# Layer 1's turns of a normed tile, one by one between other work

### What does this kernel compute?

```python
for i in range(DEPTH):
    ...
    h = modulate(rms_norm(x, norm_gains[i, 0]), sh_m, sc_m)
    if i % N_MIXERS == 0:
        h = short_conv_mixer(h, conv_w_in[j], conv_w[j], conv_w_out[j])
    else:
        h = chunked_rel_attention(h, attn_w_qkv[j], attn_rel_bias[j], attn_w_out[j])
    x = x + g_m[:, None, :] * rms_norm(h, norm_gains[i, 1])
    h = modulate(rms_norm(x, norm_gains[i, 2]), sh_f, sc_f)
    h = swiglu(h, ffn_w_gate_up[i], ffn_w_down[i])
    x = x + g_f[:, None, :] * rms_norm(h, norm_gains[i, 3])
```

### What was edited?

Two things in `attn_items`. The four turns of the next attention tile (`turns`) stood together ahead of `second`, the half rows of the down product and their posts; now they are put into `second` with one full row of 22 matmuls (two half rows) between them. The four turns of an ffn1 tile stood together behind the projections k, q, v of the next tile, ahead of its heads; now those of tiles 1, 2 and 3 stand at the head of `beside` of the next tile (`waiting`), so each falls into one of the first four steps of its heads. The turns of ffn1's last tile stay where they were, and so do those beside the heads of tile 1, where `second` is empty.

```diff
--- before.py
+++ after.py
@@ -155,7 +155,12 @@
             nxt = ("attn", t + 1)
             prenorm = [(x, nxt, b) for b in range(NB) for x in ("sq", "xn")]
             turns = [("tr", nxt, i) for i in range(4)]
-        beside = first[:24] + prenorm + first[24:] + turns + second
+        for i, turn in enumerate(turns):
+            second.insert(3 * i, turn)
+        waiting = [("tr", ("ffn1", t - 1), i) for i in range(4)] if t > 1 else []
+        beside = waiting + first[:24] + prenorm + first[24:] + second
+        if t == 1:
+            beside = prenorm + turns
         o += heads_items(t, beside)
         st, ff = ("attn", t), ("ffn1", t)
         tail = [("sq", ff, 0), ("xn", ff, 0), ("sq", ff, 1), ("xn", ff, 1), ("sq", ff, 2), ("xn", ff, 2), ("sq", ff, 3), ("xn", ff, 3)]
@@ -164,7 +169,7 @@
         after = kvq_items(t + 1, "kqv") if t + 1 < N_TILES else []
         for i in range(max(len(after), len(tail))):
             o += after[i:i + 1] + tail[i:i + 1]
-        o += [("tr", ff, i) for i in range(4)]
+    o += [("tr", ("ffn1", N_TILES - 1), i) for i in range(4)]
     first, second = ffn1_items(N_TILES - 1)
     return o + first + second
```

### What does the profiler show before the change?

How to read it: one execution, slowest core, us unless ns; L and a number is a source line. 1 busy time by engine, 2 the same in 40 slices (tenths; PEclk the granted TensorE clock), 3 DMA queues, 4 the chain that set the end, 5 groups by cost and what they waited for, 6 DMA issues and landing times.

```text
span 2326.3 us, 29498 instructions; the slowest of 8 cores (2303.7 to 2326.3 us)
## 1 busy us (share of the span) xinstructions
PE 2021.0 (87%) x11712; PEld 989.2 (43%) x11712; DVE 972.6 (42%) x1855; ACT 834.9 (36%) x1591; POOL 200.5 (9%) x398
## 2 busy tenths in 40 slices
PE   0897899968999999999888798888998889998598
PEld 0443444433444444444444444444444444544243
DVE  0252554442242424242145425645266452765242
ACT  1332343332232322222435444543445434443311
POOL 2111222120010101000000010000100010000100
PEclk9898999989999999999975589989999889999699
DMA  9998678799472827251531143425634265333432
GB/s 166 185 177 190 179 182 188 179 181 140 136 144 74 145 73 141 73 168 64 203 104 53 43 182 111 149 73 187 234 114 138 77 213 186 132 105 138 155 143 84
DMA packets 68545, 326.10 MB, mean 140 GB/s; under 512 B 8636, under 2 KB 8638, under 8 KB 50136
## 3 DMA queue, kind: packets, MB, share of 16 engines
q1 hardware_dynamic: 59672, 247.67, 31.5%
q0 software_dynamic: 8736, 76.55, 20.7%
HBM read 357.72 MB, written 68.70 MB: 183 GB/s over the span
## 4 chain that ended last, share of the span: by engine, by line
PE 67%; DMA 17%; DVE 7%; ACT 5%; issue 3%; POOL 2%; SPq 1%; DVEq 0%; ACTq 0%
PE ps L641 34%; PE ps L675 18%; DMA x<-x 6%; DMA nb<-bias_t 5%; PE ps L718 3%; PE ps L696 3%; PE ps L730 3%; DMA nbias<-nb 3%; DMA x<-xa 2%; ACT hT L831 2%; DVE z L1100 2%; DVE PT L1108 2%; PE ps L634 1%; PE ps L745 1%; PE ps L720 1%
## 5 line engine op out<-in xcount | busy, mean ns | idle before, releaser
L641 PE MATMUL ps<-hT,slot 128*128 128x512 bf16 x4704 | 1072.5, 387 | 42.4 <-DVE th L1037 12.9
L641 PEld LDWEIGHTS ps<-hT,slot 128*128 128x128 bf16 x4704 | 456.0, 99 | 601.5 <-issue 58.4
L675 PE MATMUL ps<-slot,act 128*128 128x512 bf16 x1904 | 439.5, 387 | 15.1 <-DVE act L1030 15.1
L897 ACT ACTIVATE P<-z,stats 128x640 bf16<-128x640 f32 x256 | 211.7, 827 | 357.9 <-DVE stats L1100 278.1
L675 PEld LDWEIGHTS ps<-slot,act 128*128 128x128 bf16 x1904 | 184.1, 100 | 233.3 <-issue 18.6
L1100 DVE CUSTOM_DVE_ANT_0 z<-ps,bias 128x640 f32<-128x640 f32 x256 | 209.2, 818 | 114.2 <-PE ps L718 79.8
L1037 DVE SCALAR_TENSOR_TENSOR th<-th,ps 128x512 f32<-128x512 f32 x198 | 135.8, 686 | 257.3 <-ACT th L879 257.3
L879 ACT ACTIVATE th<-ps 128x512 f32<-128x512 f32 x198 | 117.2, 593 | 348.4 <-PE ps L641 347.5
L1070 DVE TENSOR_TENSOR tres<-ps,G 128x512 f32<-128x512 f32 x144 | 98.9, 691 | 293.4 <-ACT junk L869 268.6
L730 PE MATMUL ps<-ident,P 128*128 128x128 bf16 x1280 | 134.9, 247 | 69.0 <-DVE PT L1108 37.0
L869 ACT ACTIVATE junk<-ps 128x512 bf16<-128x512 f32 x144 | 85.9, 597 | 275.0 <-PE ps L675 273.1
(11 more groups left out here) (70 smaller groups left out, 1169.9 us busy)
## 6 DMA issues: line engine op xcount, KB each, us to landing
slot<-wbf SPq DMA_DIRECT2D x96, 1024.0 KB, 5.3
x<-x SPq DMA_DIRECT2D x148, 512.0 KB, 4.4
slot<-wunits POOLq DMA_DIRECT2D x41, 1024.0 KB, 13.2
wbf<-wunits POOLq DMA_DIRECT2D x23, 1024.0 KB, 11.3
x<-xa SPq DMA_DIRECT2D x40, 512.0 KB, 12.4
bias<-nbias SPq DMA_DIRECT2D x64, 320.0 KB, 3.5
out<-x SPq DMA_DIRECT2D x16, 512.0 KB, 2.7
slot<-wunits POOLq DMA_DIRECT2D x10, 768.0 KB, 59.1
```

Of the source, the lines that this page charges most:

```text
L641: ins = e.matmul(ps[:, bank, :], lhsT=W[:, kc, c0:c0 + 128], rhs=self.hT[:, kc, :], start=(kc == 0), stop=(kc == KC - 1))
L675: ins = e.matmul(ps[:, bank, :], lhsT=lhsT, rhs=W[:, j - j0, :], start=(j == 0), stop=(j == last - 1))
L897: e.activation(out=self.P[:, i % 3, :], in_=self.z[:, i % 2, :], func=AF.Exp, bias=self.st(96 + i % 3), scale=-1.0, accum_out=self.st(104 ...
```

### How long did it take before?

| what | value |
|---|---|
| time, median of 3 runs | 2329.55 us (2329.24 to 2336.39) |
| the profiled execution: time, span of its slowest core | 2328.12 us, 2326.3 us |
| TensorE busy, share of the span | 2021.0 us, 87% |
| DVE, ScalarE busy | 972.6 us (42%), 834.9 us (36%) |
| chain that ended last: TensorE, ScalarE's evictions into hT (L831) | 67%, 2% |
| softmax's DVE pass (L1100), exponential (L897), mean | 818 ns, 827 ns |
| eviction of a turn (L831), mean of one of two | 771 ns |
| half row of the down product (11 matmuls), in 1556 to 1572 us | 2.55 us each |
| granted TensorE clock, 1536 to 1556 us (turns of an attention tile) | 0.62; TensorE busy 10.85 of 20 us |
| granted TensorE clock, 1556 to 1619 us (half rows behind them) | 0.96; TensorE busy 54.41 of 63 us |
| granted TensorE clock, 1679 to 1689 us (turns of an ffn1 tile) | 0.76; TensorE busy 4.56 of 10 us |
| granted TensorE clock, 1689 to 1710 us (first steps of heads) | 0.95; TensorE busy 21.00 of 21 us |

### What did the forecast say?

TensorE was taken as the bound. Attention turns gain 3 us, ffn1 turns lose 10, fewer unfilled steps return 1 or 2: plus 5 us, giving 2334 us, range 2320 to 2345.

### What happened to the run time?

New time over old: 1.0077, so slower.

The changed kernel took 2352.92 us (median of 6 runs, 2349.0 to 2424.34), the kernel before 2334.57 us beside it (median of 6 runs). The ratio is 1.0077, 95% interval 1.0051 to 1.0103: some 18 us slower. (Left out of the ratio are two runs of the changed kernel, 2415.07 and 2424.34 us, in which one die had a lower clock, and one of the kernel before, 2584.86 us; without them the medians are 2351.04 and 2332.76 us.)

What follows compares the result with a forecast made beforehand.

Steps and rivals of the forecast that it cites:

- The attention turns: Beside the heads of tiles 2 and 3, two groups go between half rows: 1.5 us gained in each, 3 in all.
- twice 1.6, twice 3: Wait before the transpose of P behind attention turns: about 1.6 us in two steps, 3 in two beginning with scores.
- whatever follows a turn waits for its evictions: Layer 1's shared PSUM bank: work behind a turn waits until ScalarE has drained it, two evictions of together 1.45 us.
- What goes is mostly the lower clock.: At the moved attention turns, the wait of about 2.2 us stays; mostly the lower clock goes, 1.5 us gained per group.
- 9.3 and 1.3 us were lost before: Kernel before, attention turns: 14.7 us to the first half row, about 5.4 work, 9.3 lost; 1.3 on the half row.
- The ffn1 turns: Three groups, tiles 1 to 3, moved into the next heads' first steps: some 3.5 us lost in each, 10 in all.
- The chain of waits and evictions: Ffn1 turns in the heads' first steps, up to the first gate product: about 13.6 us, against 9.1 us before.
- Fewer unfilled steps give 1 or 2 us back: Elsewhere than the moved groups, fewer unfilled steps were to return 1 or 2 us.
- The strongest way to the other side: Earlier head pipeline hides drains, half rows keep the clock up: both group kinds gain some 4 us, ending at 2312 us.

### Why was the prediction wrong?

The prediction was 2334 us, 5 us slower in sum, most likely no change; the kernel became 18 us slower (ratio 1.0077), 2352.92 us, above the range of 2320 to 2345.

**The main cause.** Every turn of layer 1 shares one PSUM bank with the transposes of P. A turn that stands last in its step makes TensorE wait for ScalarE's two evictions behind it, and often for DVE's copy of P ahead of it. The changed kernel pays this at each of the four attention turns of a tile, and there the clock falls three times in place of once. It also puts the four ffn1 turns, all of which the first gate product needs, into steps where ScalarE has exponentials to do between the evictions. The two halves of the change, made alone, cost 8.8 us (attention turns) and 8.9 us (ffn1 turns) of the 18.6 us that layer 1 grew. The proof for the attention turns is the bank. With nothing but the eight attention turns moved to other banks, layer 1 of the changed kernel became 32.7 us shorter (1162.1 to 1129.4 us) and the kernel's ratio went from 1.0077 to 0.9947. The same edit made the kernel before 21.4 us shorter (1143.5 to 1122.1 us). So with the bank out of the way the change costs 7.3 us and not 18.6: 11.3 us of the loss were the shared bank's. For the ffn1 turns no run moved the bank or the exponentials; their cause is read from the timeline alone.

**The attention turns: forecast a gain of 1.5 us for each group, 3 in all. Wrong in sign.** Four blank places ahead of the list beside the heads bring every item into the step that it has in the changed kernel. Against such a kernel, with the four turns still together, moving them apart cost 4.7 and 4.5 us in tiles 2 and 3 (225.9 and 225.9 us against 221.2 and 221.4). That a turn stays the last thing in its step and keeps its wait was right. In sum the size was right too: 9.2 us were forecast behind the four turns (twice 1.6, twice 3), and 2.48, 1.76, 2.56 and 2.14 us, 8.9 in sum, were measured. The split was not: the first turn, in a step without scores, also stood behind an exponential, and waited 2.48 us. Two steps of the sum failed, the clock (below) and the waits ahead of a turn. The turn's own wait for the copy of P out of the same bank was put at nothing; it was 0.92 and 0.99 us at two of the four turns. (The forecast also said that whatever follows a turn waits for its evictions. The rows show that only of the next user of the bank: in the kernel before, the half row behind the fourth turn followed it without a wait.) When a half row was put right behind each turn (and the turns further apart), the waits behind fell to 2.2 us in sum and the heads of tiles 2 and 3 took 9.7 and 9.6 us less than in the changed kernel, but 5.2 us of waits ahead of the turns stood.

**"What goes is mostly the lower clock." Wrong, and the larger of the two errors.** The sum took it that half rows between the turns would keep the clock up. It fell behind three of the four turns and came back only during the next product: half rows of 3.97 and 3.92 us and a pair of 5.94 us in the changed kernel, where undisturbed ones took 2.54 and 4.91 us. That is 1.4, 1.4 and 1.0 us, 3.8 in sum, where the half row behind the four turns together lost 1.2 us once. The whole heads of tiles 2 and 3 say the same (mean of both and of 8 cores): moving the turns apart, in one spacing of the list, added 2.9 us of idle time to TensorE (37.6 to 40.5) and 4.2 us to the matmuls of the down product (391 to 415 ns each), and other work became 2.5 us shorter. With the forecast's own reckoning, 9.3 and 1.3 us were lost before, and 8.9 us behind the turns, 1.9 ahead of them and 3.8 in slow products are lost now: by this estimate some 4 us more in each group, and 4.7 and 4.5 were measured. (The forecast's 1.3 us on the half row is 1.2 by the rows, 3.77 less 2.55.)

**The ffn1 turns: forecast 3.5 us lost for each group, 10 in all. Right.** With all other items held in the same steps, their move cost 3.4, 3.3 and 3.6 us in tiles 2, 3 and 4, though these figures can be read to 1 or 2 us only. The chain of waits and evictions that was laid out at 13.6 us, from the first scores to the first gate product, took 13.1 us.

**Fewer unfilled steps give 1 or 2 us back. Right in sum, by luck.** Four blank items ahead of the list, and nothing else, changed layer 1 by 1.0 us (1143.5 to 1142.5), but as 1.9 and 2.2 us lost in tiles 2 and 3 and 5.0 gained in tile 4. That gain hid the ffn1 turns' loss in tile 4, where the kernel before and the changed one both took 206.0 us.

**The strongest way to the other side** (the drains hidden, the clock kept up, 2312 us) did not come about by moving turns. (Five groups at 4 us are 20, which from 2329.55 us gives 2310 and not 2312.) A kernel below 2312 us, 0.9925 of the 2329.55 us before, came only with the bank: turns together as before, in the three banks of the products, gave a ratio of 0.9907.

### What carries over to other kernels?

When short producer items are spread through a list, put something independent right behind each, in the same step, ahead of the next user of their buffer; otherwise the wait is paid once for each item. Spread without it, the attention turns cost 4.7 and 4.5 us for a tile. With a half row behind each, and with the cost of the ffn1 turns taken off (3.4 and 3.3 us), the heads of tiles 2 and 3 come to 215.2 and 215.8 us against 221.2 and 221.4 with the turns together, a gain of some 6 us by subtraction. But look first at who shares the buffer: with another bank and no item moved, the kernel before became 0.9% faster, more than any reordering here. And hold the spacing of a merged list fixed, by blank places, when one part of a reordering is tried alone; a new length moves the other items too.

### What did the runs show of the hardware?

TensorE's granted clock, of its two levels 1.2 and 2.4 GHz, fell behind three of the four turns of the changed kernel, at waits of 2.48, 2.56 and 2.14 us. At the first it was 0.94 from 1544 to 1548.3 us, 0.64 over the half row behind (1548.3 to 1552.3 us), and 1.00 from 1552.5 on. The wait of 1.76 us behind the second turn, with half rows on both sides, left the next half row at 2.55 us. The length of the wait alone does not tell: in the kernel before, the same wait of 2.10 us ahead of a context's transpose had a half row of 2.54 us behind it in one tile and one of 3.40 us in the next, and in the changed kernel a wait of 1.53 us, 7 us behind one of 1.09, had one of 4.22 us. Timelines of TensorE, two places of the kernel before and one of the changed kernel:

```profile
1602.77 0.40 PE L753 MATMUL ps<-ident,pair 128*128 128x128 bf16 x4 [2.10 <-DVE PT L1108]
...
1604.36 2.54 PE L675 MATMUL ps<-slot,act 128*128 128x512 bf16 x11
```

```profile
1878.51 0.40 PE L753 MATMUL ps<-ident,pair 128*128 128x128 bf16 x4 [2.10 <-DVE PT L1108]
...
1880.44 3.40 PE L675 MATMUL ps<-slot,act 128*128 128x512 bf16 x11
```

```profile
1610.71 0.40 PE L758 MATMUL ps<-ident,pair 128*128 128x128 bf16 x4 [1.53 <-DVE PT L1113]
...
1612.30 4.22 PE L680 MATMUL ps<-slot,act 128*128 128x512 bf16 x11
```

A half row of 11 matmuls took 2.54 us at the upper level. Behind four turns in three steps, in the kernel with only the ffn1 turns moved, one took 4.72 us, at a granted clock of 0.54 (1551.6 to 1556.4 us); its timeline:

```profile
1547.27 1.04 PE L638 MATMUL ps<-ident,xn 128*128 128x128 bf16 x8 [2.05 <-ACT hT L835]
...
1551.60 4.72 PE L679 MATMUL ps<-slot,act 128*128 128x512 bf16 x11
```

In the changed kernel the granted clock from 1688 to 1704 us, the ffn1 turns in the first steps of the heads, was 0.71 of full speed with TensorE busy 8.0 of 16 us; before it was 0.76 from 1679 to 1689 us, at 4.56 of 10:

```profile
1688.00:1704.00 16.00, 8.04 (x58) 4.42 (x57) 4.45 (x11) 9.00 (x16) 0.00 (x0) 0.71 0.19 67
```

(The columns are the window and its length, then busy us and count of TensorE, weight loads, DVE, ScalarE and GpSimd, the granted clock, DMA's share and GB/s.)

The Trainium skill, "TensorE: Matmul & The Clock Gate", section "A second HAM failure mode: psum-queue depth-cycling", tells of a kernel in which short idle times between groups of matmuls, as it cycled through the PSUM banks, made the clock go up and down and cost throughput. This trace agrees that the clock goes down and up and that products lose by it: the half row of 3.97 us stands behind a wait for a bank of 2.48 us. Here, though, the wait is for one shared bank.
